# A two-layer transformer forward pass: attention steps interleaved with the projections around them, other VectorE instruction forms, and GpSimd's subtraction cut into quarters

## The chip, the cores and the metric

The kernel runs on one core of a Trainium2 chip. The metric is device time in microseconds (us) of one execution. Five engines work side by side and meet through semaphores: TensorE (PE; its weight loads are PEld), VectorE (DVE), ScalarE (ACT), GpSimd (POOL) and SyncE (SP), which issues the DMAs.

## The reference, cut to what matters

The input is one sequence of 256 tokens of width 1024, in fp32. Three blocks follow one another, each a mixer and a feed-forward part:

```
h += norm(mla(norm(h)))     ; h += norm(conv_ffn(norm(h)))     # block 1: latent attention, 8 heads
h += norm(diff(norm(h)))    ; h += norm(conv_ffn(norm(h)))     # block 2: differential attention, 8 heads
h += w_out(sig(ga)*(a @ w_proj_a) + sig(gb)*(b @ w_proj_b))    # block 3: two attention branches of 8 heads, hidden size 64
h += moe(norm(h))           ; out = norm(h)                    # 32 experts, two chosen for each token

diff: p_j = softmax(q_j k_j^T / 8 - slope*|i-k|), j = 0, 1;  o = (p_0 - lam*p_1) v;  o = rms_norm(o) * (1 - lam_init)
branch a: causal softmax;   branch b: softmax over the 64 keys that an indexer scores highest (eight rounds of max and replace)
```

Matrix products are carried out in three parts to keep fp32 accuracy: weight and input are each split into a high and a low half, and high·high, low·high and high·low are summed.

## The kernel before, in words

The program writes out each engine's instructions by hand, one Python block for an engine. The order in that text is the order on the engine, and nothing is planned at run time. Weights come in 1 MB **pieces** through a ring of four. SP loads a piece, ACT writes its high half (`high_of`, line 1118), POOL subtracts that from the piece to get the low half (`lows`, line 549: one instruction of 128x2048 for each piece), and PE multiplies. `by_token` (line 630) and `by_feature` (line 658) use up one piece in 48 matmuls of 256 columns or 24 of 512.

PSUM has eight banks. `plan()` (line 101) deals them out in turn to numbered groups. `full(eng, g)` waits until PE has filled a group, and `moved(eng, g)` waits until its reader has released it.

An **attention** stage (PE line 675, ACT line 1198, DVE line 1595) goes through one head for each step `s`. PE computes the scores of head s, transposes the probabilities of head s-2 and multiplies head s-3 by the values. DVE adds the bias, takes the row maximum (`tensor_reduce`), scales it by a second instruction (line 1614), and one step later divides the probabilities by their sum (lines 1625 to 1637). ACT takes the exponential, copies the transposed probabilities and the outputs. Differential attention has two score maps for each head. Beside the steps, a function `beside` can run other work on PE. In `mla_att` the projections already run beside the steps, one at a time. In the other stages they do not: `diff_att` comes after all eight pieces of q and k, runs all four pieces of v in step 1 and the four pieces of w_o after the last step; `moba_att` (branch a) runs its four gate pieces in step 1, then come four gate pieces of branch b, then `dsa_att` (branch b) with two projection pieces in step 1, and two after it. The eight rounds that choose 64 keys (lines 1819 to 1827) stand on DVE between the two branches. The output norm of `diff_att` (lines 1765 to 1768) is applied to all heads after the last step.

Rotary embedding is `rope` on DVE (line 1567): two products into scratch buffers in SBUF and a `tensor_tensor` sum of the two. `refined` (line 1476) improves an inverse square root by a Newton step on tiles of two columns.

After block 3 come the experts: 16 pairs, 201 MB of weights in 1 MB transfers through eight slots of two halves. SP starts them at `mixed_ready` (line 507), when the ring's last users are done.

Of the kernel before, what the change touches and what calls it, by code (L numbers as in the profile page):

```python
# [34 lines left out]
P = 128  # L35
# [62 lines left out]
STAGES = {"mla_att": (MH, 1), "diff_att": (DH, 2), "moba_att": (8, 1), "dsa_att": (8, 1)}  # L98


def plan():
# [18 lines left out]
    def attention(name, beside=lambda s: None, banks=None, paired=False):  # L120
        heads, maps = STAGES[name]
        sc, tr, ou = A[name] = {}, {}, {}
        for s in range(heads + 3):
            if s < heads:
                for j in range(maps):
                    sc[s, j] = one(banks and banks[0][(s + j) % len(banks[0])])
# [30 lines left out]
    for name, n in [("x1", 4), ("x2", 4), ("diff_q", 8)]:  # L157
        groups(name, n)
    attention("diff_att", at_step(1, "diff_v", 4))
    for name, n in [("diff_t", 4), ("diff_o", 4), ("x3", 4), ("x4", 4), ("qi", 2), ("ki", 2), ("qi_t", 2), ("qa", 2),  # L160
                    ("ki_t", 2), ("index", 8), ("ka", 2), ("qa_t", 2), ("va", 2), ("ka_t", 2), ("qb", 2), ("kb", 2),
                    ("qb_t", 2), ("vb", 2), ("kb_t", 2)]:
        groups(name, n)
    attention("moba_att", at_step(1, "ga", 4))
    groups("gb", 4)
    attention("dsa_att", at_step(1, "pa", 4))
    for name, n in [("pb", 4), ("mix_t", 4), ("hyb_o", 4), ("x5", 4), ("router", 2), ("pos", 1)]:
        groups(name, n)
    W, w = {}, 0
    for name, n in [  # L170
        ("dq", 3), ("dkv", 2), ("up", 6), ("mla_wo", 4), ("ffn0", 3 * FM),
        ("qk", 8), ("v", 4), ("diff_wo", 4), ("ffn1", 3 * FM),
# [8 lines left out]
def build(nc, A, cst, out):  # L181
    G, A_, BANK, TURNS, W = plan()
    ctx = ExitStack()
    with ctx:
# [115 lines left out]
        down_squares, down_ready = sem("down_squares"), sem("down_ready")  # L300
        roped = sem("roped")
        post_squares = sem("post_squares")
        neg_max, exped, probs = sem("neg_max"), sem("exped"), sem("probs")
        o_ready, scored, mixed_ready = sem("o_ready"), sem("scored"), sem("mixed_ready")
# [69 lines left out]
        def _(sp):  # L374
# [27 lines left out]
            def post_gains(n, src):  # L402

                sp.wait_ge(*((h_ready, 2 * n) if n else (down_ready, 2)))
# [70 lines left out]
            weights(W["qk"], A["diff_w_qkv"][0], [(0, 8, 256 * n, 256) for n in range(8)])  # L475
            pre_gains(3, A["norm_g"][1, 2])
            post_gains(2, A["norm_g"][1, 1])
            for n in range(2):
                weights(W["v"] + 2 * n, A["diff_w_qkv"][0][:, 2048 + 512 * n:2560 + 512 * n], two)
# [68 lines left out]
        def _(pool):  # L548
            def lows(p, n=PIECE, turn=0):

                pool.wait_ge(high_ready, p + 1 + TURN * turn)
                pool.tensor_tensor(low[:, p % PARTS, 0:n], raw[:, p % RING, 0:n], high[:, p % PARTS, 0:n],  # L552
                                   ALU.subtract).then_inc(low_ready, 1)
# [10 lines left out]
            while p < W["end"]:  # L564
                lows(p, WIDTH[p])
# [4 lines left out]
        def _(pe):  # L570
# [104 lines left out]
            def attention(name, q_of, k_of, values, by_tokens, ready, beside=None):  # L675
# [4 lines left out]
                for s in range(heads + 3):  # L680
# [26 lines left out]
                    if s >= 3:  # L707
                        hd = s - 3
                        moved(pe, tr[hd])
                        b = begin(ou[hd])  # L710
                        if by_tokens:
                            for t in range(NT):
                                for k in range(NT):
                                    ins = pe.matmul(b[:, t * P:t * P + P], pT[:, hd % 2, k, t * P:t * P + P],
                                                    values(hd, k), start=k == 0, stop=k == NT - 1)
                        else:
                            v = [values(hd, k) for k in range(NT)]
# [5 lines left out]
                        end(ins, ou[hd])  # L723
# [16 lines left out]
            for t in range(NT):  # L740
                pe.wait_ge(down_ready, t + 1)
                transposes(G["mla_t"] + t, [cqn[:, t, P * k:P * k + P] for k in range(3)])
            for t in range(NT):
                transposes(G["mla_t2"] + t, [ckvn[:, t, P * k:P * k + P] for k in range(2)] + [krr[:, t, :]])
# [32 lines left out]
            def rotated_queries(n):  # L777
                pe.wait_ge(roped, n + 1)
# [98 lines left out]
            for n in range(8):  # L877
                pe.wait_ge(low_ready, W["qk"] + n + 1)
                w = parts(W["qk"] + n, KT, 256)
                by_feature(G["diff_q"] + n, [[y[:, :, P * x:P * x + P] for y in w] for x in range(2)], X, KT)  # L880
                owed[0] += 1

            def diff_values(s):
                for hf in range(2 if s == 1 else 0):
                    by_token(G["diff_v"] + 2 * hf, W["v"] + 2 * hf, X, [4, 4], [512])
                for g in range(4 if s == 1 else 0):
                    moved(pe, G["diff_v"] + g)
# [4 lines left out]
                      lambda s: [] if s else range(G["diff_q"], G["diff_q"] + 8), diff_values)  # L892
            outputs_moved("diff_att")
            keep_clock(4, begin(G["diff_t"]))
            for t in range(NT):
                pe.wait_ge(o_ready, t + 1)
                for q in range(2):
                    transposes(G["diff_t"] + 2 * t + q, [otok[:, t, P * k:P * k + P] for k in range(4 * q, 4 * q + 4)])
            for g in range(4):
                moved(pe, G["diff_t"] + g)  # L900
            square_out("diff_o", W["diff_wo"], X)
# [7 lines left out]
            n_rot = [4]  # L909
# [7 lines left out]
            def rotated(name):  # L917

                for t in range(NT):
                    pe.wait_ge(roped, n_rot[0] + t + 1)  # L920
                    transposes(G[name + "_t"] + t, [rr[:, t, P * k:P * k + P] for k in range(1 if name == "ki" else 4)])
                n_rot[0] += NT
# [19 lines left out]
            for kind, name in [(columns, "ka"), (rotated, "qa"), (columns, "va"), (rotated, "ka"), (columns, "qb"),  # L942
                               (columns, "kb"), (rotated, "qb"), (columns, "vb"), (rotated, "kb")]:
# [1095 lines left out]
```

## Time and profile before

| what | value |
|---|---|
| median of 3 runs | 1425.67 us (1424.09 to 1430.08) |
| profiled execution | 1426.64 us, span from first to last instruction 1424.8 us |
| PE busy | 1331.2 us (93%), mean granted clock 0.978 |
| POOL busy | 570.0 us (40%), 128 subtractions, 569.8 us |
| DVE busy | 557.5 us (39%) |
| ACT busy | 545.0 us (38%) |
| HBM read | 339.10 MB |

The profile is one execution. Busy shares average over stages that are limited by different things, so the rows further down are taken from single stages. A number in square brackets behind a timeline row is the time that the engine had been idle, and the arrow names what it waited for.

### The profile page before, as it was taken

The page shows a single profiled execution, that of the slowest core. Times are in us where ns is not written, and L with a number is a line of the kernel's source. Part 1 is how long each engine was busy: PE and PEld are TensorE (multiplying, and loading weights), DVE is VectorE, ACT ScalarE, POOL GpSimd, SP SyncE. Part 2 cuts the span into 40 slices and gives each one's busy share as a digit, 9 for nine tenths or more (in the row PEclk, how much of TensorE's full clock was granted, in tenths as well). Part 3 has the DMA queues.
Part 4 walks back from the last instruction along what each step waited for, and adds up shares of the span by engine and source line. Part 5 has one row for each costly group of instructions (what it writes and reads, how often), then busy time and mean ns, then how long its engine had stood idle before and what let it go on. Part 6 is the DMA issues. An engine that isn't in the chain of part 4 may idle for free.

```text
span 1424.8 us, 19820 instructions
## 1 busy us (share of the span) xinstructions
PE 1331.2 (93%) x7721; PEld 970.8 (68%) x7721; DVE 557.5 (39%) x1199; ACT 545.0 (38%) x850; POOL 570.0 (40%) x132
## 2 busy tenths in 40 slices
PE   6999999999977899999999897889999999999996
PEld 5767999998856799998888574674454454444442
DVE  4543444443264444445456487241121111112112
ACT  4553655555455455555454645211111111111112
POOL 5532888885642398787568552300000000000000
PEclk9999999999998999999999998989999999999999
DMA  7631665654531286664345421568999999999995
GB/s 265 211 89 59 198 187 187 197 200 156 177 118 30 71 245 188 188 196 155 132 165 179 146 89 59 222 250 341 423 422 423 422 423 422 423 423 423 423 423 229
DMA packets 164259, 341.20 MB, mean 239 GB/s; under 512 B 11001, under 2 KB 113754, under 8 KB 139610
## 3 DMA queue, kind: packets, MB, share of 16 engines
q1 hardware_dynamic: 164186, 340.18, 64.5%
q8 instruction: 51, 0.84, 0.2%
q14 instruction: 22, 0.18, 0.0%
HBM read 339.10 MB, written 1.05 MB: 239 GB/s over the span
## 4 chain that ended last, share of the span: by engine, by line
PE 78%; DVE 9%; DMA 7%; ACT 2%; SPq 2%; issue 1%; POOL 1%; ACTq 0%; DVEq 0%
PE bank L590 16%; PE bank L592 16%; PE bank L591 16%; PE bank L1054 12%; DMA ring<-in_w 6%; PE bank L1078 6%; PE bank L1005 4%; PE bank L689 2%; SPq L525 2%; PE bank L600 1%; PE bank L1035 1%; PE bank L721 1%; DVE att L1613 1%; DVE room L1609 1%; DVE xn L1637 1%
## 5 line engine op out<-in xcount | busy, mean ns | idle before, releaser
L552 POOL TENSOR_TENSOR low<-raw,high 128x2048 fp32r<-128x2048 f32 (+4 forms) x128 | 569.8, 4479 | 349.0 <-ACT high L1123 349.0
L590 PE MATMUL bank<-xh,high 128*128 128x256 f32 x872 | 243.6, 279 | 6.4 <-POOL low L552 4.1
L1123 ACT ACTIVATE high<-raw 128x2048 fp32r<-128x2048 f32 (+4 forms) x128 | 234.8, 1847 | 26.5 <-PE bank L590 18.4
L591 PE MATMUL bank<-xl,high 128*128 128x256 f32 x872 | 242.7, 278 | 0.0
L592 PE MATMUL bank<-xh,low 128*128 128x256 f32 x872 | 242.6, 278 | 0.0
L1054 PE MATMUL bank<-ring,room 128*64 128x512 f32 x768 | 228.3, 595 | 6.4 <-DMA ring<-in_w 4.8
L590 PEld LDWEIGHTS bank<-xh,high 128*128 128x128 f32 x872 | 163.8, 188 | 9.4 <-POOL low L552 4.5
L592 PEld LDWEIGHTS bank<-xh,low 128*128 128x128 f32 x872 | 165.1, 189 | 0.0
L591 PEld LDWEIGHTS bank<-xl,high 128*128 128x128 f32 x872 | 163.8, 188 | 0.7
L590 PE MATMUL bank<-high,xh 128*128 128x512 f32 (+4 forms) x400 | 153.9, 385 | 10.4 <-DVE xl L1502 4.8
L592 PE MATMUL bank<-high,xl 128*128 128x512 f32 (+4 forms) x400 | 151.3, 378 | 0.0
L591 PE MATMUL bank<-low,xh 128*128 128x512 f32 (+4 forms) x400 | 150.6, 376 | 0.0
L1054 PEld LDWEIGHTS bank<-ring,room 128*64 128x64 f32 x768 | 71.3, 137 | 113.8 <-issue 113.8
L1078 PE MATMUL bank<-ring,room 128*64 128x512 f32 x384 | 113.5, 595 | 0.7 <-ACT room L1440 0.7
L590 PEld LDWEIGHTS bank<-high,xh 128*128 128x128 f32 x400 | 76.4, 191 | 27.2 <-issue 8.2
L592 PEld LDWEIGHTS bank<-high,xl 128*128 128x128 f32 x400 | 76.1, 190 | 14.5
L591 PEld LDWEIGHTS bank<-low,xh 128*128 128x128 f32 x400 | 76.3, 191 | 13.5
L1440 ACT ACTIVATE room<-bank 128x512 f32<-128x512 f32 x16 | 9.6, 598 | 193.7 <-PE bank L1065 193.7
L591 PE MATMUL bank<-low,hh 128*128 128x512 f32 x192 | 75.4, 393 | 0.0
L592 PE MATMUL bank<-high,hl 128*128 128x512 f32 x192 | 75.2, 392 | 0.0
L590 PE MATMUL bank<-high,hh 128*128 128x512 f32 x192 | 75.2, 391 | 0.0
L1296 ACT ACTIVATE room<-bank,room 128x256 f32<-128x256 f32 x64 | 32.7, 562 | 107.4 <-PE bank L592 106.8
(208 smaller groups left out, 1821.2 us busy)
## 6 DMA issues: line engine op xcount, KB each, us to landing
ring<-in_w SPq DMA_DIRECT2D x144, 1024.0 KB, 24.3
raw<-in_ffn_w_up SPq DMA_DIRECT2D x88, 512.0 KB, 4.9
room<-in_w SPq DMA_DIRECT2D x24, 1024.0 KB, 21.1
xspare<-in_w SPq DMA_DIRECT2D x24, 1024.0 KB, 26.0
raw<-in_ffn_w_down SPq DMA_DIRECT2D x44, 512.0 KB, 3.9
raw<-in_w_in SPq DMA_DIRECT2D x44, 512.0 KB, 4.2
raw<-in_diff_w_qkv SPq DMA_DIRECT2D x24, 512.0 KB, 4.6
raw<-in_mla_w_o SPq DMA_DIRECT2D x8, 512.0 KB, 5.1
```

The lines of the kernel that those rows point to most:

```text
L525: sp.dma_start(halves[c][a].unsqueeze(1), w[:, bass.ds(8 * i + (2 * j + e), 1), a * HALF:a * HALF + HALF]).then_inc(arrived[c][a], 16)
L552: pool.tensor_tensor(low[:, p % PARTS, 0:n], raw[:, p % RING, 0:n], high[:, p % PARTS, 0:n], ALU.subtract).then_inc(low_ready, 1)
L590: first = pe.matmul(out_, a[0], b[0], start=start, stop=False)
L591: pe.matmul(out_, a[0], b[1], start=False, stop=False)
L592: return first, pe.matmul(out_, a[1], b[0], start=False, stop=stop)
L600: ins = pe.transpose(b[0:cols, at:at + rows], src, ident[0:rows, 0:rows])
L689: ins = pe.matmul(b[:, t * S:t * S + S], qs[n][:, t * P:t * P + P], ks[n], start=n == 0, stop=n == len(qs) - 1)
L1005: ins = pe.matmul(bank[2 + k // 4][:, P * (k % 4):P * (k % 4) + P], xn[:, t, P * k:P * k + P], Sel[:, t].rearrange("p e c -> p (e c)"), st ...
L1054: ins = pe.matmul(bank[x][CAP * e:CAP * e + CAP, :], XgT[:, k, CAP * e:CAP * e + CAP], rows_of(j, x, e, k, EF), start=k == 0, stop=k == KT ...
L1078: ins = pe.matmul(bank[1 + hf][CAP * e:CAP * e + CAP, :], hidT[:, k, CAP * e:CAP * e + CAP], rows_of(j, 2, e, k, D)[:, 512 * hf:512 * hf + ...
L1123: act.activation(high[:, p % PARTS, 0:n], raw[:, p % RING, 0:n], ACT.Copy).then_inc(high_ready, 1)
L1296: act.activation(fbuf[b][a], bank[b][:, a * S:a * S + S], ACT.Identity, bias=par(3, a), scale=par(1, a)).then_inc(centre, 1)
```

## The change: what it does

1. **`diff_att` is woven.** The twelve pieces of q, k and v come in a mixed order (`QKV`): five are used before the first step, the others one in each of steps 0 to 6, and two pieces of w_o in steps 8 and 10. The output norm is applied to pairs of heads at DVE steps 5, 7, 9 and 11 (`outputs_scaled`), the pair is transposed one step later (`outputs_transposed`), and two pieces of w_o stand behind the last step. Outputs of two heads share one PSUM bank (bank 3 for all four pairs), scores take banks 0, 1 and 7. The second map's exponentials stay in PSUM. `guess` (an inverse square root on ACT) now stands among the exponentials.
2. **Branches a and b become one stage `hyb_att` of 16 heads.** The two pieces of vb run in steps 0 and 1, the eight gate pieces in steps 2 to 9, the projections in steps 10, 12 and 16 and after the last step. The eight rounds of max and replace run on DVE in steps 0 to 7, one in each. The sigmoids run on ACT in steps 3, 5, 7 and 9.
3. **VectorE forms.** The division of probabilities is a `tensor_scalar` with an accumulator output; the scaling of the row maximum is gone (the sign and the scale go into the keys, and the maximum becomes a minimum); `refined` works on single columns; `rope` and `rotated_queries` write one product back into PSUM, so that the last sum reads PSUM and SBUF in place of SBUF twice. Semaphores `roped` and `down_ready` are replaced by the bank's release.
4. **GpSimd.** `lows` issues four instructions of a quarter for each piece, except for 28 of the 33 pieces of each feed-forward part (the fifth to the last but one).

```diff
-STAGES = {"mla_att": (MH, 1), "diff_att": (DH, 2), "moba_att": (8, 1), "dsa_att": (8, 1)}
+STAGES = {"mla_att": (MH, 1), "diff_att": (DH, 2), "hyb_att": (16, 1)}
+QKV = ["q0", "k0", "q1", "k1", "q2", "v0", "k2", "v1", "q3", "v2", "k3", "v3"]
...
-            def lows(p, n=PIECE, turn=0):
+            def lows(p, n=PIECE, turn=0, steps=1):
...
+                step = n // steps
+                for at in range(0, n, step):
+                    ins = pool.tensor_tensor(low[:, p % PARTS, at:at + step], raw[:, p % RING, at:at + step],
+                                             high[:, p % PARTS, at:at + step], ALU.subtract)
+                ins.then_inc(low_ready, 1)
...
-                    lows(p, WIDTH[p])
+                    lows(p, WIDTH[p], steps=1 if p >= W[f"ffn{l}"] + 4 else 4)
```

On PE:

```diff
+            def diff_beside(s):
+                if s in (6, 8, 10):
+                    outputs_transposed(s // 2 - 3)
+                if s in (0, 2, 4, 6):
+                    by_token(G[f"diff_v{s // 4}"], W["qkv"] + 5 + s, X, [4], [512], k_from=2 * (s % 4), k_all=KT)
+                elif s in (1, 3, 5):
+                    two_heads(G[f"diff_q{s}"], W["qkv"] + 5 + s)
+                elif s in (8, 10):
+                    moved(pe, G[f"diff_t{s // 2 - 4}"])
+                    square_out("diff_o", W["diff_wo"], X, s // 2 - 4, 1)
...
+            def hyb_beside(s):
+                if s < 2:
+                    by_token(G["vb"], W["vb"] + s, X, [4], [512], k_from=4 * s, k_all=KT)
+                    if s == 0:
+                        rotated("kb")
+                elif s < 10:
+                    name = ("ga0", "ga1", "gb0", "gb1")[s // 2 - 1]
+                    by_token(G[name], W["vb"] + s, X, [4], [512], k_from=4 * (s % 2), k_all=KT)
+                elif s in (10, 12):
+                    projected("a", s // 2 - 5)
+                elif s == 16:
+                    projected("b", 0)
```

On DVE:

```diff
-                            link(dve.tensor_reduce(att[:, 0, c, j, :], src, AX, ALU.max))
-                        dve.tensor_scalar(att[:, 1, c, 0:maps, :], att[:, 0, c, 0:maps, :], -scale, None,
-                                          ALU.mult).then_inc(neg_max, 1)
+                            ins = dve.tensor_reduce(att[:, 1, c, j, :], src, AX, ALU.min)
+                        ins.then_inc(neg_max, 1)
...
+                            ins = dve.tensor_scalar(p0, p0, r0, None, ALU.mult, ALU.add, accum_out=att[:, 0, c, 0, t:t + 1])
...
+                                ins = dve.scalar_tensor_tensor(p0, bank[BANK[g]][:, t * S:t * S + S], att[:, 3, c, 1, t:t + 1],
+                                                               p0, ALU.mult, ALU.add)
...
+            def outputs_scaled(m):
+                dve.wait_ge(pair_squares, 4 * m + 4)
+                r = rs_o[:, 4 * m:4 * m + 4]
+                refined(r, ss_o[:, 4 * m:4 * m + 4], P, 4)
...
+                dve.tensor_copy(st[:, 27:28], r[:, 0:1]).then_inc(o_ready, 1)
...
+            def hyb_beside(s):
+                if s < TOPK // 8:
+                    for t in range(NT):
+                        ins = dve.max(top8[:, t, :], work[s % 2][:, t, :])
...
+                if s == 13:
...
+                            dve.tensor_tensor(x, bank[BANK[g]][:, :], x, ALU.mult).then_inc(bank_moved[BANK[g]], 1)
```

## Rows read from the trace of the kernel before

**Rows 1.** The page's slices: busy tenths in 40 equal slices of the span.
```profile
PE   6999999999977899999999897889999999999996
DMA  7631665654531286664345421568999999999995
```

**Rows 2.** Windows: length, busy us of PE, PEld, DVE, ACT, POOL (instructions); PEclk; DMA share; GB/s.
```profile
402.10:449.10 47.00, 29.24 (x164) 23.58 (x165) 37.68 (x82) 29.94 (x105) 6.29 (x2) 0.82 0.21 59
800.00:825.00 25.00, 18.25 (x78) 10.35 (x78) 19.88 (x44) 14.91 (x41) 4.50 (x1) 0.86 0.24 85
860.60:893.10 32.50, 22.87 (x88) 12.46 (x86) 23.12 (x48) 16.61 (x44) 8.06 (x2) 0.79 0.10 33
905.00:950.00 45.00, 39.09 (x177) 31.67 (x176) 16.27 (x41) 11.26 (x17) 9.16 (x2) 0.89 0.94 368
950.00:967.00 17.00, 14.65 (x74) 11.25 (x74) 5.88 (x30) 1.28 (x1) 0.00 (x0) 0.80 0.03 11
```

**Rows 3.** Timeline of PE: first and last matmul of the two stretches that change.
```profile
332.29 0.36 PE L590 MATMUL bank<-xh,high 128*128 128x256 f32 x1 [0.59 <-issue]
...
470.94 0.39 PE L592 MATMUL bank<-high,xl 128*128 128x512 f32 x1
...
762.81 0.48 PE L590 MATMUL bank<-high,xh 128*128 128x512 f32 x1
...
903.92 0.39 PE L592 MATMUL bank<-high,xl 128*128 128x512 f32 x1
```

**Rows 4.** Timeline of ACT: copies of two projections that follow one another, a piece each.
```profile
338.02 0.60 ACT L1160 ACTIVATE room<-bank 128x512 f32<-128x512 f32 x1 [0.26 <-PE bank L592]
...
343.46 0.60 ACT L1160 ACTIVATE room<-bank 128x512 f32<-128x512 f32 x1 [3.03 <-PE bank L592]
```

**Rows 5.** Timeline of PE: transposes, values and scores of one differential head.
```profile
415.26 0.66 PE L702 MATMUL bank<-cs,xn 128*128 128x128 f32 x4 [0.98 <-DVE xn L1635]
...
415.94 1.16 PE L714 MATMUL bank<-room 128*128 128x128 f32 x8
...
417.03 1.14 PE L689 MATMUL bank<-room 64*128 64x256 f32 x8
```

**Rows 6.** Chain of waits: values, then scores of two heads of the branches (start, us).
```profile
823.92 1.76 PE bank L721 x8
...
847.88 1.07 PE bank L689 x8
```

**Rows 7.** Timeline of DVE: bias, maximum, and the last step of dividing probabilities.
```profile
411.68 0.69 DVE L1609 SCALAR_TENSOR_TENSOR room<-cs,bank 128x512 f32<-128x512 f32 x1
412.40 0.69 DVE L1613 TENSOR_REDUCE att<-room 128x2 f32<-128x512 f32 x1
...
414.33 0.88 DVE L1635 SCALAR_TENSOR_TENSOR xn<-xn,att 128x256 f32<-128x256 f32 x2
```

**Rows 8.** Timeline of DVE: one line with POOL at work, then with POOL idle.
```profile
800.99 4.70 DVE L1637 TENSOR_SCALAR xn<-xn,att 128x256 f32<-128x256 f32 x2
...
807.31 0.61 DVE L1637 TENSOR_SCALAR xn<-xn,att 128x256 f32<-128x256 f32 x2
```

**Rows 9.** ACT by line (busy us, mean ns | idle before).
```profile
L1210 ACT ACTIVATE xn<-room,att 128x256 f32<-128x256 f32 x64 | 31.9, 499 | 48.7 <-DVE att L1614 48.7
L1358 ACT ACTIVATE xl<-bank 128x128 fp32r<-128x128 f32 x16 | 4.2, 265 | 1.0 <-PE bank L714 0.9
```

**Rows 10.** Timeline of ACT: a table load and the instruction behind it.
```profile
436.19 1.28 ACT L1156 ACT_TABLE_LOAD   x1
437.48 0.20 ACT L1156 ACTIVATE eps_t<-eps_t 128x1 f32<-128x1 f32 x1
```

**Rows 11.** POOL's subtraction by shape (busy us, mean ns | idle before).
```profile
L552 POOL TENSOR_TENSOR low<-raw,high 128x2048 fp32r<-128x2048 f32 x118 | 544.4, 4640 | 322.7 <-ACT high L1123 322.7
...
L552 POOL TENSOR_TENSOR low<-raw,high 128x576 fp32r<-128x576 f32 x1 | 1.4, 1442 | 12.7 <-ACT high L1123 12.7
```

**Rows 12.** Timeline of PE: the third piece of the first feed-forward part.
```profile
151.41 0.39 PE L590 MATMUL bank<-xh,high 128*128 128x256 f32 x1 [1.93 <-POOL low L552]
```

More of the change, by code:

```diff
@@ L125, in attention @@
                 for j in range(maps):
-                    sc[s, j] = one(banks and banks[0][(s + j) % len(banks[0])])
+                    sc[s, j] = one(banks and banks[0][(maps * s + j) % len(banks[0])])
             beside(s)
@@ L474, in _ @@
             ffn(0, behind0)
[L475 to L479, printed above, removed]
+            for x, name in enumerate(QKV):
+                n = int(name[1])
+                if name[0] == "v":
+                    piece = (4 * (n % 2), 4, 2048 + 512 * (n // 2), 512)
+                else:
+                    piece = (0, 8, 1024 * (name[0] == "k") + 256 * n, 256)
+                weights(W["qkv"] + x, A["diff_w_qkv"][0], [piece])
+                if x == 4:
+                    pre_gains(3, A["norm_g"][1, 2])
+                    post_gains(2, A["norm_g"][1, 1])
             square(W["diff_wo"], A["diff_w_o"][0])
@@ L891, in _ @@
                       lambda hd, k: vtok[:, k, P * hd:P * hd + P], True,
[L892 to L901, printed above, removed]
+                      diff_ready, diff_beside)
+            moved(pe, G["diff_t2"])
+            square_out("diff_o", W["diff_wo"], X, 2, 1)
+            outputs_transposed(3)
+            moved(pe, G["diff_t3"])
+            square_out("diff_o", W["diff_wo"], X, 3, 1)
             keep_clock(WAIT, begin(G["x3"]))
@@ L1196, in _, with attention @@
             heads_done = [0]
-            def attention(name, scale, biased, output, between=None):
+            def attention(name, biased, output, between=None):
                 heads, maps = STAGES[name]
@@ L1349, in diff_values @@
                     for t in range(NT):
[L1350 to L1352 removed]
+                        g = G[f"diff_v{s // 4}"] + t
+                        copy(g, vtok[:, t, 512 * (s // 4):512 * (s // 4) + 512], bank[BANK[g]][:, :])
             def head_out(g, hd, b):
[L1356 to L1359 removed]
@@ L1360, in head_out @@
-                copy(g, otok[:, :, P * hd:P * hd + P], b[:, 0:S].rearrange("p (t d) -> p t d", t=NT))
-            attention("diff_att", HD_SCALE, True, head_out, diff_values)
-            g = list(A_["diff_att"][2].values())[-1]
-            moved(act, g)
-            guess(rs_o[:, 0:16], ss_o[:, 0:16], P)
-            act.wait_ge(o_ready, 1)
-            high_tiles("diff_t", TILE_HALVES, 4, scale=st[:, 15:16])
+                if hd % 2:
+                    full(act, g)
+                    for x in range(4):
+                        at = 2 * (hd - 1) + x
+                        squares(ss_o[:, at:at + 1], b[:, P * x:P * x + P], score[:, x // 2, P * (x % 2):P * (x % 2) + P],
+                                pair_squares)
+                    act.wait_ge(pair_squares, 2 * (hd + 1))
+                    guess(rs_o[:, 2 * hd - 2:2 * hd + 2], ss_o[:, 2 * hd - 2:2 * hd + 2], P)
@@ L1368, in _ @@
+            attention("diff_att", True, head_out, diff_beside)
             split(W["diff_wo"] + 5)
+            outputs_high(3)
             out_sums(group_banks(G["diff_o"]))
@@ L1842, in _ @@
+            moved(dve, G["kb"] + 1)
+            attention("hyb_att", lambda s: (selm if s >= 8 else caus, -1.0), output, hyb_beside)
+            for n in range(2):
+                for t in range(NT):
+                    moved(dve, G[f"gb{n}"] + t)
             for t in range(NT):
```

407 lines of the change are left out of this document (220 added, 187 removed).

## The prediction, written before the changed kernel ran

> **What bounds the kernel now.** I read the page's slices first. PE is busy in nine tenths or more of most of them; the exceptions before the experts lie in the second of the two attention regions and in `diff_att`, and the DMA engines are full only from slice 28 on [rows 1]. So the kernel has two parts. In the first, PE sets the pace, with holes. In the second, the experts' weights set it.
>
> The windows size the holes. From 402.10 to 449.10 (the steps of `diff_att` behind v) PE is busy for 29.24 of 47.00 us at a granted clock of 0.82 (a mix of the full 2.4 GHz, 1.0 in these rows, and of 1.2 GHz), with DVE busy 37.68 and POOL 6.29. The steps of branch a hold PE for 18.25 of 25.00 us (clock 0.86), those of branch b for 22.87 of 32.50 (clock 0.79) [rows 2]. In these windows PE has no projection left to run while DVE and ACT work through a head.
>
> Whether time saved there reaches the end is read from the next windows. The experts' weights start at 905 us, the DMA share is 0.94 until 950, and then 0.03 until 967: all slots are full before PE begins to use them [rows 2]. The transfers take up again when PE frees a slot, so both PE's first expert and the stream behind it move with the end of block 3. What is saved before 904 us is saved at the end, and I leave the rest of the span as it is.
>
> **Durations.** A projection piece costs PE 343.46 − 338.02 = 5.44 us; I use 5.45 [rows 4]. A differential head costs it 1.14 (scores) + about 0.55 (transposes, shown as 0.66 with their latency) + 1.16 (values) = 2.85 us [rows 5]. A head of the branches costs 1.07/2 + 0.55 + 1.76/2 = 1.97 us [rows 6, 5]. On DVE, 512 elements of bias or maximum take 0.69, so two maps take four of them, 2.84 us with gaps, and 256 elements with two tensors 0.44 each [rows 7].
>
> **`diff_att`, from 332.3 to 471.2 now** (470.94 and one spacing) [rows 3]. After: five pieces, 27.25, to 359.5. Steps 0 and 1 cost 1.14 + 5.45 = 6.6 each, step 2 adds transposes (7.15), steps 3 and 4 cost 2.85 + 5.45 = 8.3 each: 396.5. These steps are PE's. DVE has 2.84 for the bias and maximum and about 2.5 for the division (reciprocal 0.2, two products by 0.44, two scalars 0.3, two sums by 0.45, a copy 0.16), 5.3 in all. ACT has 1.9 for a high half, four exponentials by 0.5, four squares by 0.26 for every second head [rows 9], copies of 0.6 to 1.2 and table loads of 1.28 [rows 10], about 7.3. Both fit under 8.3.
>
> From step 5 on the single output bank couples PE to DVE. PE may write the values of the next pair only when the pair before has been scaled, and DVE scales it after its work on the step's scores and on the head before: 1.14 + 2.84 + 2.5 + 2.4 (twelve small instructions, a 0.69 product, three waits) = 8.9 us after the step's start. Step 5 costs 8.9 + 1.16 = 9.95 with the wait, step 6 is 8.3 + 0.55 = 8.85: 415.3. Step 7 has no piece to hide it and costs 10.0, of which PE stands still for 6.7: 425.3. Step 8: 0.55 + 5.45 + 0.55 + 1.16 = 7.7, to 433.0. Step 9: squares 1.1, table load and estimate 1.6, the rest of the scaling 1.7, values 1.16, to 438.6. Step 10: 7.15, to 445.75. Third piece of w_o: 451.2. The last pair: transposes 0.55, high part 0.7, low part 0.75: 453.2, and the last piece: 458.65. That is 12.5 us earlier. The clock is the other half: today a stretch with holes is granted 0.79 to 0.86 [rows 2], and the three waits over 2 us should lose some 3 us to it. **Gain 9.5.**
>
> **The two branches, from 762.8 to 904.15 now** [rows 3]. After: step 0 is 0.53 + 5.45 + 0.87 (transposes of kb) = 6.85, step 1 5.98, step 2 6.53, steps 3 to 10 0.53 + 5.45 + 0.55 + 0.88 = 7.41 each (59.3), step 11 without a piece 3.4 (DVE must have subtracted the low half of the output before), step 12 7.41: 852.3. DVE has 1.4 + 1.25 + 0.42 for a head and about 1.8 for the round of max and replace that now stands beside it, 4.9 of 7.41; ACT has some 5.9. Steps 13 to 15 have no piece, and at step 13 DVE puts four gate products of 0.69 ahead of the next scores: step 14 ends 9.4 us after 13 began, step 15 at 12.75, step 16 with its piece at 19.7, steps 17 and 18 at 23.2, the last output's halves at 24.1, the last piece at 29.6. Sum 881.9 against 904.15: 22.2, less 2 for the clock. **Gain 20.**
>
> **VectorE forms.** The rows show why they matter in the woven steps. Two products that take 0.61 us with POOL idle take 4.70 with POOL at work [rows 8], and now POOL works beside every step. The new form, with an accumulator, is nowhere in this trace. Its bounds are 0.3 (the old form undisturbed) and 2.35 each; I take 0.44, as for other forms that run at the same speed with POOL at work. Weaving without them would cost DVE some 4 us in each step. Elsewhere they save little, because PE seldom waits for the stalled instructions: 0.5.
> The Trainium skill, "SBUF — State Buffer", Who interferes with whom, says that a `tensor_scalar` which also writes its accumulator, and any DVE instruction with at most one SBUF input outside two-port modes, does not contend with GpSimd. No run here shows the accumulator form.
>
> **GpSimd in quarters.** From 576 to 2048 elements the subtraction grows from 1.442 to 4.640 us [rows 11]: 2.17 ns an element and 0.19 us fixed. 512 elements then cost 1.30, a piece 5.2 to 5.4 in place of 4.64, just under PE's 5.45. So a long row of pieces stays PE's, with nothing over. It shows where a piece is late today: the third piece of each feed-forward part, at which PE waits 1.93 us [rows 12], is still quartered, so +0.7 twice; and at the start of the kernel the fourth piece comes about 1.5 later. **Loss 2.9.** The bounds are 0 (fixed part unchanged by overlap) and some 70 us (below).
>
> **Sum.** −9.5 − 20 − 0.5 + 2.9 = −27.1 against the profiled execution of 1426.64 (span 1424.8 and 1.84 around it): 1399.5. It lies 0.97 above the median of the runs, so 1398.6 for a median; I say 1398.
>
> The other rule that bears on this speaks against the change. In the woven steps exponentials alternate with the inverse square root (five loads in `diff_att`) and with the sigmoid (eight in `hyb_att`). The trace shows a load of 1.28 us, and the next instruction starts 1.29 after it began [rows 10]. The Trainium skill, "ScalarE: Activation LUTs", What ACT_TABLE_LOAD costs, gives 1283 ns for the load and as much again for a drain, 2.66 us for a switch, and asks to group calls by set. The load agrees; the drain does not show. By the page ACT would have 7.3 of 7.41 us in a branch step and one more switch on the path in step 9: 2 to 3 us more, 1401.
>
> **Rivals.**
> *Everything is covered.* If the pair scaling and the gate products hide, only PE's work is left: `diff_att` 27.25 + 7·5.45 + 8·2.85 + 4·5.45 + 4·0.55 = 112.2, a gain of 26.7; the branches 14·5.45 + 16·1.97 + 0.87 = 108.7, a gain of 32.6. With the loss of 2.4 it gives 1369. For it: 2.4 for a scaling is my estimate. Against it: one output bank for four pairs. Chance 0.2.
> *The new forms still wait for POOL.* A quarter holds DVE for up to 1.3, some 1.2 for a head; `diff_att` from step 5 on is DVE's and loses 8, the branches 2: 1408. Against it: only one SBUF input. Chance 0.12.
> *Slower: POOL becomes the bound.* If a quarter costs more than read from these whole instructions, POOL paces every long row of pieces: about 19 pieces that follow one another at 5.45 (start of `diff_att`, the projections of block 3 up to kb, w_out) and 21 woven at 7.4 to 8.3. At p us for a piece the loss is 19·(p − 5.45) + 21·(p − 7.6), each where positive, and some 3·(p − 4.64) at the kernel's start. It eats the gain of 30 at p = 6.7, that is 1.67 for a quarter in place of 1.30; at p = 8 the kernel takes 1398 − 3 + 48 + 8 + 10 = 1461. For it: 72 of 128 pieces are cut, and no instruction shorter than 576 elements is in the trace. Against it: the straight line through five shapes. Chance 0.08.
> *The weave does little*, because ACT's order (copy of the transposed probabilities ahead of the exponentials) stretches each woven step by over 1.5 us: about 1420, chance 0.05.
>
> **How the numbers follow.** My forecast has 0.55. Its own range, with 5 us for the clock and 10 for the scaling chain either way, is 1384 to 1410. The likelier rivals reach from 1369 to 1408; I give 1366 to 1418, which leaves out POOL as the bound, the weak weave and the edges. A measurement of this kernel tells 0.5% (7 us) from no change. Faster by more: 0.55 + 0.2 + 0.12 and a part of the last, 0.88; within: the rest of it, 0.04; slower: 0.08.
>
> **What would show it.** Right: windows over the woven steps with PE busy over 9 of 10 at clock 1.0; a period of 8.3 and 7.4 us; PE waiting at step 7 and 9 of `diff_att` for DVE's scaling; POOL instructions of 1.3; the accumulator form at 0.44 with POOL at work; the same 520 us from the first expert transfer to the end. Wrong: quarters over 1.5 with PE waiting for POOL in the projections; DVE instructions of over 1 us in the woven steps; an expert stream that starts early and ends no earlier.

## The result, and the profile after

| kernel | median us (runs) | before, same chip | ratio, 95% interval |
|---|---|---|---|
| changed | 1419.79 (13) | 1426.81 | 0.9943 [0.9930, 0.9955] |
| forecast | 1398, range 1366 to 1418 | | |

The kernel became faster by 7 us in place of 28; the median lies 1.8 us above the range. Runs of the changed kernel spread over 1414.1 to 1422.3; the profiled one took 1416.16 us (span 1414.4), 10.5 less than that of before, so the ledger below is of 10.5 and not of 7.

The page's slices, as [rows 1] with the granted clock: the dent of before in the second attention region (slices 23 and 25 to 27, counted from 1) is smaller but still there.

```profile
PE   6999999999987899999999998889999999999996
PEclk9999999999998999999999997999999999999998
DMA  7631565654641176665455440659999999999995
```

Windows (columns as in [rows 2]): `diff_att` steps 0 to 6, then 7 to 9; the branches' steps 0 to 10, then 11 to the end; the start of the experts.

```profile
362.00:417.00 55.00, 53.41 (x351) 45.51 (x350) 35.22 (x103) 36.43 (x81) 38.97 (x33) 1.00 0.47 154
417.00:447.00 30.00, 18.22 (x86) 15.49 (x85) 13.71 (x54) 17.25 (x45) 6.10 (x5) 0.77 0.26 71
754.00:842.00 88.00, 86.86 (x384) 65.03 (x383) 47.53 (x137) 60.13 (x95) 57.77 (x47) 1.00 0.44 144
842.00:894.00 52.00, 42.91 (x159) 28.20 (x158) 22.18 (x58) 18.40 (x41) 13.06 (x11) 0.84 0.07 20
894.00:939.00 45.00, 38.73 (x178) 31.50 (x176) 16.35 (x38) 11.26 (x16) 10.00 (x8) 0.88 0.92 360
```

The woven steps fill PE at the full clock (53.41 of 55.00, 86.86 of 88.00), as forecast. The branches still end hardly earlier. The timeline of PE shows where the two stretches begin and end, to hold against [rows 3]; the first two rows bound `diff_att`, the third and the last the branches.

```profile
333.33 0.36 PE L627 MATMUL bank<-xh,high 128*128 128x256 f32 x1 [0.59 <-issue]
...
465.05 0.39 PE L629 MATMUL bank<-high,xl 128*128 128x512 f32 x1
...
753.29 1.04 PE L637 MATMUL bank<-cs,room 128*128 128x128 f32 x8
754.26 1.13 PE L726 MATMUL bank<-room 64*128 64x256 f32 x4
756.52 0.47 PE L627 MATMUL bank<-high,xh 128*128 128x512 f32 x1 [1.14 <-DVE room L1672]
...
893.74 1.04 PE L637 MATMUL bank<-cs,room 128*128 128x128 f32 x8
```

The branches' two ends in the kernel before:

```profile
762.01 1.03 PE L600 MATMUL bank<-cs,room 128*128 128x128 f32 x8
...
904.15 1.04 PE L600 MATMUL bank<-cs,room 128*128 128x128 f32 x8
```

`diff_att` takes 465.05 − 333.33 = 131.7 us in place of 138.65 (7 less). For the branches I measure from the last transposes of qb to the first of the gated sum, which both kernels have: 753.29 to 893.74, **140.45 us**, against 762.01 to 904.15, **142.1**: 1.7 less. A further 2.1 us fell in the second feed-forward part, where PE was full in both profiles; I have no cause for it. It is spread over the whole part: its 256-column matmuls follow one another every 117 to 118 ns (median) in the profile of before, and every 113 to 114 ns in that of the changed kernel, as in the first feed-forward part of both; the granted clock is 1.00 there in the profile of before. With only one profile of the kernel before, nothing ties this to the change. From the gated sum to the end it is 520.7 us in both, as forecast.

### The profile page after: what moved, and what is told of

Same layout as the page of the kernel before. It is cut to its first block, busy times and chain, and to the rows that moved or that the text cites. A ratio compares the mean times of both kernels' runs of the same rounds, so it can differ in the third digit from the quotient of the medians.

```text
span 1414.4 us, 20163 instructions
## 1 busy us (share of the span) xinstructions
PE 1328.7 (94%) x7717; PEld 967.0 (68%) x7717; DVE 515.1 (36%) x1323; ACT 553.6 (39%) x852; POOL 598.7 (42%) x348
## 4 chain that ended last, share of the span: by engine, by line
PE 81%; DMA 7%; DVE 6%; ACT 2%; SPq 2%; POOL 1%; issue 1%; ACTq 0%; DVEq 0%
PE bank L627 16%; PE bank L629 16%; PE bank L628 16%; PE bank L1117 12%; PE bank L1141 6%; DMA ring<-in_w 6%; PE bank L1068 3%; PE bank L726 3%; SPq L559 2%; PE bank L760 2%; PE bank L637 2%; PE bank L1098 1%; POOL low L588 1%; PE bank L656 1%; PE bank L752 1%
## 5 line engine op out<-in xcount | busy, mean ns | idle before, releaser
L588 POOL TENSOR_TENSOR low<-raw,high 128x512 fp32r<-128x512 f32 (+6 forms) x344 | 598.5, 1777 | 310.8 <-ACT high L1186 310.8
L1223 ACT ACTIVATE room<-bank 128x512 f32<-128x512 f32 (+2 forms) x74 | 40.9, 574 | 93.1 <-PE bank L637 33.6
```

The lines of the kernel that those rows point to most:

```text
L588: ins = pool.tensor_tensor(low[:, p % PARTS, at:at + step], raw[:, p % RING, at:at + step], high[:, p % PARTS, at:at + step], ALU.subtract)
L1223: act.activation(dst, src, func, scale=scale).then_inc(bank_moved[BANK[g]], 1)
```

## The experiments

Twelve kernels, each compared with the kernel before on the same chip. On these chips the kernel before had medians of 1426.2 to 1428.2 us, so a difference between medians of two rows of the table is good to about 2 us at best. "Stretch" is the branches' stretch just defined, from each profile. The branches of e_whole, e_plain_quarters, e_plain_whole and e_banks are woven and not paired, as in the changed kernel: 137.0 to 140.4 us, so that a single profile tells a stretch to some 3 us.

| kernel | median us (runs) | ratio, 95% interval | stretch |
|---|---|---|---|
| e_whole | 1413.14 (6) | 0.9903 [0.9880, 0.9926] | 138.7 |
| e_plain_quarters | 1424.38 (12) | 0.9969 [0.9956, 0.9983] | 137.0 |
| e_plain_whole | 1421.20 (12) | 0.9955 [0.9941, 0.9970] | 138.6 |
| e_paired | 1405.90 (4) | 0.9848 [0.9820, 0.9875] | 124.6 |
| e_unwoven | 1415.36 (6) | 0.9918 [0.9894, 0.9942] | 133.0 |
| e_respaced | 1401.34 (6) | 0.9820 [0.9792, 0.9848] | 121.2 |
| e_banks | 1406.46 (4) | 0.9858 [0.9830, 0.9887] | 137.3 |
| e_all | 1386.67 (5) | 0.9712 [0.9690, 0.9734] | 121.2 |
| e_unwoven_pairs | 1412.08 (5) | 0.9894 [0.9875, 0.9912] | 131.7 |
| e_unwoven_plain | 1423.03 (10) | 0.9975 [0.9961, 0.9989] | 141.0 |
| e_all_plain | 1398.39 (5) | 0.9828 [0.9803, 0.9853] | 125.3 |
| e_all_late | 1382.89 (5) | 0.9714 [0.9695, 0.9733] | 121.2 |

### A head's scores, alone and in pairs (e_paired)

In the changed kernel the timeline of PE shows, for a branch head between two pieces, values, scores and the piece behind them:

```profile
833.53 1.08 PE L760 MATMUL bank<-room 128*64 128x256 f32 x4
834.54 1.13 PE L726 MATMUL bank<-room 64*128 64x256 f32 x4
835.60 0.50 PE L627 MATMUL bank<-high,hh 128*128 128x512 f32 x1
```

From start to start the scores hold PE for 1.06 us and the values for 1.01, with four matmuls each. I had read 1.07 for eight in [rows 6] and halved it. The edit, on PE:

```diff
-                    if s < heads:
+                    both = name == "hyb_att"
+                    for z in ((s, s + 1) if s % 2 == 0 else ()) if both else (s,):
+                      if z < heads:
...
-                                qs, ks = q_of(s, j), k_of(s, j)
+                                qs, ks = q_of(z, j), k_of(z, j)
```

> In the branches TensorE issues the scores of an even head and of the odd one after it back to back at the even head's step (their operands lie on partitions 0 to 63 and 64 to 127). My theory: in the changed kernel one head's scores cost 1.07 us because nothing runs beside them, in the kernel before two neighbours together cost 1.07: eight times 1.07 less TensorE work in a stage that TensorE sets up to step 11, 5 to 9 us faster than the changed kernel, and rows of 1.1 us for eight matmuls of two heads. Rival (1.07 is the latency of a lone group, and the next work runs behind it anyway): the rows show about 2.1 for the pair, and the time is within 2 us of the changed kernel.

Measured: 1405.90, 14 us faster than the changed kernel, more than the 5 to 9 expected. The rows of PE, a pair and the piece behind it:

```profile
782.76 1.14 PE L728 MATMUL bank<-room 64*128 64x256 f32 x8
783.83 0.50 PE L627 MATMUL bank<-high,xh 128*128 128x512 f32 x1
```

Two heads now take 1.07 us together. They lie on different halves of the partitions, and here they ran at the same time, with nothing between them. The Trainium skill, "TensorEngine Tiling (Array Packing)", Key Properties, says that different tiles of the array work in parallel; the trace agrees, 1.07 for two against 1.06 for one. Eight pairs save 8.5 us, but the stretch fell by 12 to 16: the rest is read as waits and the clock. Windows of the changed kernel around its steps 11 to 15:

```profile
845.00:850.00 5.00, 4.08 (x10) 2.29 (x11) 2.44 (x8) 2.07 (x6) 0.10 (x1) 0.65 0.66 210
850.00:855.00 5.00, 5.00 (x17) 3.92 (x16) 2.00 (x8) 2.89 (x5) 1.24 (x1) 0.67 0.00 0
...
870.00:875.00 5.00, 3.99 (x12) 2.01 (x11) 2.98 (x9) 2.27 (x8) 4.20 (x4) 0.50 0.02 3
```

and the paired kernel at the same steps:

```profile
835.00:840.00 5.00, 4.56 (x28) 2.85 (x26) 1.48 (x6) 3.00 (x8) 4.49 (x4) 1.00 0.00 0
...
845.00:850.00 5.00, 4.57 (x25) 2.87 (x25) 1.95 (x7) 3.00 (x8) 4.78 (x4) 1.00 0.00 0
```

In the changed kernel the window from 845 holds the end of a wait of 1.46 us and the fall of the clock, and the next one a full piece that pays for it (busy throughout, clock 0.67). In the paired kernel the same wait is 0.4 us, and the clock stays at 1.00. It is no fixed price: a second wait of 1.47 us in the changed kernel (at 861) left the clock at 1.00, and so did the wait of 1.47 us at step 11 in e_whole's profile.

### What the weave of the branches is worth (e_unwoven, e_unwoven_plain, e_unwoven_pairs)

The edit puts back the two stages of before, `moba_att` and `dsa_att`, with their pieces before and between them; all else is as changed.

```diff
-"hyb_att": (16, 1)}
+"moba_att": (8, 1), "dsa_att": (8, 1)}
...
+            branch("moba_att", "a", qaT, kaT, va, lambda s: gates("a") if s == 1 else None)
+            gates("b")
+            branch("dsa_att", "b", qbT, kbT, vb, lambda s: projected("moba_att", "a", (hh, hl)) if s == 1 else None)
```

> The two branches as two stages with the projections before and between them, as in the kernel before; the rest (diff_att woven, new VectorE forms, quarters) as in the changed kernel. My theory: a branch head costs TensorE 2.7 us when its scores stand alone, the unwoven steps took 2.9, so the weave has little to fill, and with forms that don't wait for GpSimd the unwoven stage loses its stalls too: within 5 us of the changed kernel, either side. Rival, the one of my prediction: the weave fills 20 us of holes, so without it the kernel is 10 to 20 us slower than the changed one.

Measured: 1415.36, if anything faster than the changed kernel, and a stretch of 133.0 against 137 to 140. The timeline of PE without a piece beside it:

```profile
812.09 1.13 PE L719 MATMUL bank<-room 64*128 64x256 f32 x4
813.15 0.66 PE L732 MATMUL bank<-cs,xn 128*128 128x128 f32 x4
813.74 1.08 PE L753 MATMUL bank<-room 128*64 128x256 f32 x4
814.75 1.13 PE L719 MATMUL bank<-room 64*128 64x256 f32 x4
```

This step takes 2.66 us with PE full in it, and later ones up to 2.9 with 0.2 of waiting: with the new forms hardly a hole is left to weave into. In the kernel before, steps between two stalls looked the same, with 2.81 us from transposes to transposes:

```profile
809.93 0.66 PE L702 MATMUL bank<-cs,xn 128*128 128x128 f32 x4
810.51 1.08 PE L721 MATMUL bank<-room 128*64 128x256 f32 x4
811.52 1.13 PE L689 MATMUL bank<-room 64*128 64x256 f32 x4
812.74 0.66 PE L702 MATMUL bank<-cs,xn 128*128 128x128 f32 x4
```

PE's waits in the stretch (total us, times, longest) were those for the old division form. Before:

```profile
PE bank L702 <- DVE xn L1637: 14.9, 8, 6.3
```

Two of the eight make up 11.1 of the 14.9 us. They stand at the first head of each branch, behind the only two products of the division that ran beside GpSimd in that kernel: the row at 800.99 in [rows 8], and the row of VectorE shown last here.

```profile
805.75 1.12 PE L702 MATMUL bank<-cs,xn 128*128 128x128 f32 x4 [4.86 <-DVE xn L1637]
...
869.13 1.11 PE L702 MATMUL bank<-cs,xn 128*128 128x128 f32 x4 [6.27 <-DVE xn L1637]
...
864.33 4.75 DVE L1637 TENSOR_SCALAR xn<-xn,att 128x256 f32<-128x256 f32 x2
```

Unwoven, with the new form:

```profile
PE bank L732 <- DVE xn L1696: 5.3, 9, 1.4
PE bank L753 <- ACT room L1208: 1.3, 1, 1.3
```

So 9.6 us of these waits and 9.1 us of the stretch are gone without the weave, and the weave gives 4 to 7 back (by the stretch; the two kernels' intervals overlap). To see that it is the form (the expectations call it port-free), the division was put back to the old one in the unwoven kernel, with whole pieces on GpSimd (the edit of e_whole, below):

```diff
-                            ins = dve.tensor_scalar(p0, p0, r0, None, ALU.mult, ALU.add, accum_out=att[:, 0, c, 0, t:t + 1])
+                            ins = dve.tensor_scalar(p0, p0, r0, None, ALU.mult)
...
```

> The branches as two stages, the division in its old form, GpSimd in whole pieces: the branches as in the kernel before. My theory: the port-free form is what emptied the holes there. From the last transposes of qb to those of the gated sum the unwoven run takes 133.0 us, the kernel before 142.1 with 14.9 us of waits for the division; with the old form the stretch takes 140 to 145 again, and the kernel 4 to 10 us more than the unwoven run, less what whole pieces give back (1417 to 1424). Rival: the other changes (fewer instructions per head, signs folded away) shortened it: the stretch stays under 136.

Measured: 1423.03, and the stretch is back at 141.0, with this row among PE's waits:

```profile
PE bank L732 <- DVE xn L1696: 10.3, 7, 4.9
```

The theory held: the stretch is 8.0 us longer than unwoven with the new form. Two things differ between these kernels, the form and the pieces on GpSimd. But in the unwoven kernel no product of the new form took more than 0.48 us, beside GpSimd or not, so the pieces' size cannot have held it up; what quarters alone would have done for the old form here was not run. The last corner of the square (the edit of e_paired on the two unwoven stages):

> The branches as two stages (as in the run without the weave), with the scores of two heads back to back. It completes a square: weave yes or no, pairs yes or no. My theory: unwoven, the steps without a piece take 2.7 to 2.9 us, as much as VectorE's own work for a head (1.4 bias and maximum, 1.3 division, 0.4 low half), so a TensorE head of 2.2 in place of 2.7 brings next to nothing: within 4 us of the unwoven run (1411 to 1418), so that the weave pays by 5 to 12 us only once pairs have made room for it. Rival: TensorE's work set the unwoven steps: 6 us or more faster than the unwoven run.

Measured: 1412.08, 3.3 below the unwoven run (the intervals overlap); the stretch is 131.7, and the waits for the division rose to 11.6 us. VectorE sets the pace there: in the middle of branch a it is busy for 12.35 of 14.00 us, with GpSimd idle.

```profile
802.00:816.00 14.00, 10.08 (x55) 5.51 (x52) 12.35 (x39) 8.79 (x26) 0.00 (x0) 1.00 0.19 71
```

Pairs are worth 14 us woven and 3 unwoven; the weave costs 4 without pairs and gains 6 with them.

### Forms and quarters (e_whole, e_plain_quarters, e_plain_whole)

```diff
-                    lows(p, WIDTH[p], steps=1 if p >= W[f"ffn{l}"] + 4 else 4)
+                    lows(p, WIDTH[p], steps=1)
...
-                lows(p, WIDTH[p], steps=4)
+                lows(p, WIDTH[p], steps=1)
```

> GpSimd subtracts every piece in one instruction, as before; all else as in the changed kernel. My theory: the new VectorE forms need no protection from GpSimd, and a quartered piece costs 5.0 us in place of 4.64, so that whole pieces give back what the third pieces of the feed-forward parts (2 times 0.6) and the start lose: 1 to 4 us faster than the changed kernel, 1416 to 1419 median. Rival: forms are left that wait for a whole 4.6 us instruction (the rotations, the low halves), and the quarters shorten those waits: 5 to 15 us slower than the changed kernel.

> The division's products in the old form, without accumulator, in the changed kernel, with the quarters. My theory: each product may wait for one quarter, up to 1.3 us, 2.0 to 2.6 us a head; the steps with a piece beside them hide that (VectorE has 5 of 8.2 us), the steps without one don't (about 4 in diff_att, 6 in the branches): 5 to 15 us slower than the changed kernel. Rival (the quarters alone would have done): within 3 us of the changed kernel.

> Old form of the division's products and whole pieces on GpSimd: the weave alone. My theory: a product waits up to 4.6 us for GpSimd once or twice a head, VectorE then has 9 to 10 us in a step of 8.2 and becomes the bound of both woven stages: 25 to 50 us slower than the changed kernel, that is slower than the kernel before. Rival: the waits fall beside TensorE's pieces, and it is under 10 us slower.

Measured: whole pieces 1413.14, 6.7 below the changed kernel, more than the 1 to 4 expected (the intervals of the ratios just don't meet); old form 1424.38 with quarters, 4.6 above the changed kernel and so between theory and rival, and 1421.20 with whole pieces. By the medians quarters cost 3 to 7 us with either form (with the old form the intervals overlap), and no run shows that they save any. They do shorten the old form's stalls: in e_plain_quarters the products of the branches took at most 1.4 us, as expected, but one in `diff_att` lay over five quarters (minimum/median/maximum ns of all 64):

```profile
L1713 DVE TENSOR_SCALAR xn<-xn,att x64: 341/353/5685, 66.3 to 884.6; 128x256 f32<-128x256 f32 x64
```

POOL by shape, changed kernel:

```profile
L588 POOL TENSOR_TENSOR low<-raw,high 128x512 fp32r<-128x512 f32 x248 | 311.1, 1291 | 246.0 <-ACT high L1186 246.0
```

Four by 1.291 are 5.16 us in place of 4.64. At the late third piece of the second feed-forward part PE now waits 2.56 us (before 2.12, e_whole 1.91); in the changed kernel's profile the clock falls to 0.66 there (490 to 495), in e_whole's it stays at 1.00:

```profile
490.95 0.38 PE L627 MATMUL bank<-xh,high 128*128 128x256 f32 x1 [2.56 <-POOL low L588]
```

That fall isn't shown to be the quarters' doing: in e_all, below, with whole pieces, PE waits 1.92 us at this place and the clock fell too (0.72 in the window shown), while in e_paired, with quarters, PE waits 2.34 us and the clock stayed at 1.00.

```profile
480.00:485.00 5.00, 4.31 (x26) 4.31 (x27) 3.99 (x10) 3.47 (x5) 5.00 (x2) 0.72 0.66 189
```

My third expectation missed: woven with the old form and whole pieces it is 1.4 us slower than the changed kernel, not 25 to 50. The stalls are there, up to 4.7 us for one product:

```profile
L1713 DVE TENSOR_SCALAR xn<-xn,att x32: 341/353/4687, 772.1 to 877.9; 128x256 f32<-128x256 f32 x32
```

but the branches' stretch is 138.6, as with the new form (138.7): beside the pieces they cost nothing that the stretch shows. The form is worth 8 us over whole pieces (1421.2 − 1413.1), 6.4 of them in `diff_att` (148.7 from the transposes of x2 to those of x3, against 142.3).

### The waits of diff_att (e_banks)

One row of PE's waits in the changed kernel's `diff_att` holds nearly all of them:

```profile
PE bank L752 <- DVE room L1852: 13.4, 3, 7.1
```

```diff
-            groups("diff_o", 4, [4, 5, 6, 7])
+            groups("diff_o", 4, [4, 5, 7, 1])
-    attention("diff_att", diff_beside, ([0, 1, 7], 2, 3), paired=True)
+    attention("diff_att", diff_beside, ([0, 1, 7], 2, [3, 6, 3, 6]), paired=True)
...
-                if s in (6, 8, 10):
-                    outputs_transposed(s // 2 - 3)
+                if s == 6:
+                    outputs_transposed(0)
...
                     square_out("diff_o", W["diff_wo"], X, s // 2 - 4, 1)
+                    outputs_transposed(s // 2 - 3)
```

> diff_att of the changed kernel with two output banks in turn (3 and 6) in place of one, the last product's sums in banks 4, 5, 7 and 1, and at steps 8 and 10 the piece of w_o ahead of the transposes of the scaled pair. My theory: the three waits of 13.4 us in all are for the one bank, and the stretches at 1.2 GHz (420 to 430, 440 to 450) follow from them: 9 to 14 us faster than the changed kernel. Rival: VectorE's chain of a head is the bound there, the wait moves from the values to the transposes: 0 to 4 us faster.

Measured: 1406.46, 13 below the changed kernel. The row is gone; these are the longest in its place. The edit also changed the order at steps 8 and 10, so the 13 us are those of both; the row that went is the wait for the bank.

```profile
PE bank L739 <- DVE xl L1586: 2.5, 1, 2.5
PE bank L627 <- DVE xl L1586: 2.2, 2, 1.6
```

### Spreading the pieces, and all together (e_respaced, e_all, e_all_plain, e_all_late)

On PE, and on VectorE (last line); ScalarE's splits and sigmoids follow. Pairs are kept.

```diff
-                elif s < 10:
+                elif s in (2, 4, 5, 6, 8, 9, 10, 12):
...
-                elif s in (10, 12):
+                elif s in (13, 14):
...
-                if s == 13:
+                if s == 15:
```

> Scores of the branches in pairs, and the pieces of projections spread so that steps 3, 7, 11 and 15 have none (13, 14 and 15 follow one another without one in the changed kernel), the gate products at step 15. My theory: TensorE waits where two steps without a piece follow one another; a lone one lies in the shadow of its neighbours. In the run with pairs alone 9 us of the stage are such waits and what the clock of 1.2 GHz makes of the work behind them: 4 to 9 us faster than that run, 1397 to 1402. Rival: each step without a piece waits for its own head, wherever it stands: within 2 us of the run with pairs alone.

Measured: 1401.34, 4.6 below the run with pairs alone, inside the range given, but the intervals of the two ratios overlap, so that the runs alone don't show a gain. The profile agrees with the theory: the stretch is 3.4 us shorter, PE's longest wait in it is 1.1 us, and the clock stays at 1.00 throughout.

The edits of e_paired, e_respaced, e_banks and e_whole together:

> Pairs, spread pieces, two output banks and whole pieces on GpSimd together. My theory: the parts add, 14 for the pairs, 6 for the spreading, 11 for the banks, 4 for whole pieces, from 1420: about 1385, between 1379 and 1392. Rival: they don't add, since TensorE's work without any wait is all that is left to gain in each stage and whole pieces stall the forms that still share a port with GpSimd: 1395 or more.

Measured: 1386.67, within the range. The parts nearly add: by the medians above they come to 38.5 us alone (13.9, 4.6, 13.3 and 6.7), and together to 33.1. The stretch is 121.2 us, and PE's window over it, against 130.77 of 141 in the changed kernel:

```profile
746.00:868.00 122.00, 115.12 (x549) 85.12 (x548) 67.28 (x194) 78.80 (x135) 64.36 (x15) 1.00 0.34 113
```

The same with the old division:

> The version with pairs, spread pieces, two banks and whole pieces, with the division in its old form. My theory: with TensorE's holes closed there is little slack for a product that waits up to 4.6 us for GpSimd: 6 to 20 us slower than that version (1393 to 1407). Rival: beside pieces the stalls are covered, as they were in the branches of the changed kernel (138.6 us with the old form and whole pieces, 140.4 as changed): within 4 us of it.

Measured: 1398.39, 11.7 slower than e_all by the medians (7.6 between the two profiled executions, 4.1 of it in the branches): with the holes closed, the new form counts again.

e_all with the second scaled pair's transposes one step later (ScalarE's high and VectorE's low half follow):

```diff
-        if s in (6, 8, 10):
-            groups(f"diff_t{s // 2 - 3}", 1, [2])
+        if s in (6, 9, 10):
+            groups(f"diff_t{(6, 9, 10).index(s)}", 1, [0 if s == 9 else 2])
```

> The same version, with the transposes of the second scaled pair of diff_att in bank 0 and after the values of step 8, so that the transposes of the probabilities don't wait 2.45 us for the low half in bank 2. My theory: the waits of 0.80 and 2.45 at 425 to 429 us go, and with them the stretch at 1.2 GHz behind them (2.5 us): 2 to 5 us faster, 1382 to 1385. Rival: the piece of step 10 then waits for the same low half instead: within 2 us.

Measured: 1382.89, with `diff_att` 2.7 us shorter in the profile and no fall of the clock in it, but the ratio is that of e_all (0.9714 against 0.9712), so that the runs don't tell the two apart. Both beat the kernel before by 2.9% and the changed kernel by 2.3%. The last one's slices:

```profile
PE   6999999999998899999999998899999999999996
PEclk9999999999999999999999999999999999999998
```

## Why the prediction was wrong, step by step

| term | forecast | profile or runs |
|---|---|---|
| `diff_att` | −9.5 | −6.9 |
| branches | −20 | −1.7: −9.1 without the weave (8.0 of it the division's form), weave +7.4 (by the runs +4) |
| forms elsewhere | −0.5 | −1.0 in block 3 up to qb, not shown to be theirs: the clock fell there before (0.66 from 695 to 700) and not after; 6 us of the gain in `diff_att` hang on them |
| quarters | +2.9 | +1.0 up to `diff_att`; 3 to 7 by the runs |
| experts | 0 | 0 |

**The step that failed is the price of a branch head, 1.97 us.** The runs show 2.60 woven and 2.66 unwoven: the scores alone cost 1.06 and not 0.53, the values 1.01 and not 0.88. The row in [rows 6] was true, but it is of heads 0 and 1 of branch b: in the first two steps PE has no transposes or values to do yet. From step 2 on these stand between two heads, in the kernel before (811.52 above, four matmuls) as in the woven one.

```profile
847.81 1.14 PE L689 MATMUL bank<-room 64*128 64x256 f32 x8
```

Sixteen heads make 10 to 11 us, about half of the 20 by which the forecast end of the branches was missed; that alone would give some 1408. Steps 4 to 10 took 8.2 us each in place of 7.41: 0.66 of that is the head, and 0.15 the piece, which took 5.6 and not 5.45.

**With it fell the reading of the holes.** I took the 16 us of idle PE in the windows of [rows 2] for a lack of pieces. They were 14.9 us of waits for one line of VectorE, 11.1 of them behind the two stalls of the kind in [rows 8]; that row stood first among PE's waits in the kernel before. The new form closes most of them without any weave. I had put that form at 0.5 beyond the woven steps, because "PE seldom waits for the stalled instructions", and thought that the weave could not do without it. It was the other way round: the form is worth 8 us of the unwoven stretch and nothing that shows in the woven one.

**The clock was priced at 2 us.** From step 11 on I forecast 40.4 us and measured 51.0 (842.74 to 893.74): 10.6 more. Five scores and eight values make 3.7 of it; in five windows of 5 us between 845 and 880 the granted clock was 0.50 to 0.78, 8.5 us of lost clock, part of it while PE waited.

**`diff_att` held.** Its step 7 was forecast 55.75 us after step 0 and came at 55.46; the waits at steps 5, 7 and 9 came at 1.6, 7.1 and 4.7. The forecast's own terms leave 1.65, 7.15 (10.0 less 2.85; it says 6.7) and 3.85 (1.1 + 1.6 + 1.7 less 0.55) for them. The shortfall of 2.6 is the pieces before step 0 (28.4 in place of 27.25), that last wait (0.8) and, for the rest, mostly work at the lower clock beyond the 3 us put down for it. The cause that I gave, one output bank, is shown by e_banks, in which the row of that wait is gone.

**The quarters**: 1.291 us was forecast as 1.30, and the third pieces at +0.7 came at +0.6 and +0.4. What I did not see is the clock, which may fall behind such a wait. The rival of GpSimd as the bound (1.67 a quarter) did not come. "Still wait for POOL" did not either: the new form took 477 ns on average, with 83 for reading the accumulator, where I took 440. Of its 64 products 21 ran beside a POOL instruction, and none of the 64 took more than 481.

```profile
L1713 DVE TENSOR_SCALAR_CACHE_REDUCE xn<-xn,att 128x256 f32<-128x256 f32 x64 | 28.1, 477 | 1.1
L1713 DVE DVE_READ_ACCUMULATOR xn<-xn,att 128x1 f32 x64 | 5.3, 83 | 0.0
```

Of the rivals, "the weave does little, 1420" met the time by luck, since the mechanism that I gave for it did not come: ScalarE was not late in the woven steps (PE 86.86 of 88.00), PE itself was the bound, and so the switches of tables beside them cost nothing that PE's rows show. Open stay the 2.1 us in the second feed-forward part, and how much of the 6.7 us of the quarters is the clock.

## What to carry to other kernels

Before work is woven into holes, ask what made each hole: a hole that one stalled instruction makes belongs to that instruction, and what is left may already be full. Price an operation by a row in which its neighbours are those it will have, since the scores of two heads on different halves of the partitions cost one as neighbours and two when a piece or transposes came between them. Read the longest rows of the waits before taking idle time for missing work. A wait can cost more than its own length if the clock falls behind it and a long piece follows, so steps without cover may be cheaper alone than in a row; the profiles of e_respaced and e_all bear that out, the run times of e_respaced alone don't.

## What the runs showed of the hardware that I had not expected

- Two heads' scores on partitions 0 to 63 and 64 to 127 take 1.07 us together and 1.06 each when a piece stands between them. Two heads' values gain little as neighbours: 1.76 us together [rows 6], 1.01 each alone.
- In the changed kernel the granted clock fell behind a wait of 1.46 us and stayed low through full work (850 to 855: PE busy 5.00 of 5.00 at 0.67). The same wait did not cost it elsewhere, and it also fell once where PE had hardly paused (e_whole, 665 to 690: PE busy 24.25 of 25.00, clock 0.86, 3.5 us lost). That is of the size by which runs of one kernel differ.
- Products that took up to 4.7 us beside GpSimd in place of 0.35 cost the branches nothing that shows where TensorE had pieces of 5.6 us to do beside them (138.6 against 138.7), and 4.1 us once its other holes were closed (125.3 against 121.2).
